# Gated delta rule in two pairs of heads: the block inversion in six PSUM banks, and the order of work around it

## The edit

The levels of a pair now use six banks, three per head: two for the first product of each level and one for the second, which is emptied by one VectorE operation instead of two. Banks 6 and 7 are left for other work: decode products, row turns, outer products and sums of squares. The first pair's decode products come ahead of its levels. Both of the second pair's key products come ahead of the first chain, the scaling of its keys moves from GpSimd to VectorE, and its decode inputs are prepared at the end of the first chain. The first pair's tail is issued between the second pair's levels on each engine, as are the second pair's decode products.

```diff
+        def z_bank(s, hf):
+            return 3 * s + hf
+
+        def xy_bank(s):
+            return 3 * s + 2
+
+        def sum_bank(q):
+            return 6 + q % 2
...
+            def products_16_z(pair):
+                for s, h in heads(pair):
+                    need(pe, level_ready[s], pair, 1)
+                    need(pe, x0_ready[s], pair, 1)
+                    for hf in range(2):
+                        for c in range(4 * hf, 4 * hf + 4):
+                            mm = pe.matmul(ps[:, z_bank(s, hf), (c % 4) * P:(c % 4 + 1) * P], masked_a[pair][s][:, c], inv[s][:, c], start=True, stop=True)
+                        mm.then_inc(z_done[s].sem, 1)
+
+            def products_16_xy(pair):
+                for s, h in heads(pair):
+                    need(pe, y0_ready[s], pair, 1)
+                    for c in range(NBLK):
+                        if c % 4 == 0:
+                            need(pe, z_out[s], pair, c // 4 + 1)
+                        mm = pe.matmul(ps[:, xy_bank(s), c * 64:(c + 1) * 64], z_mat[pair][s][:, c], halves(invT[h][:, c], BASE_LEVEL)[:, :, 1], start=True, stop=True)
+                    mm.then_inc(xy_done[s].sem, 1)
+
+            def products_16_turn(pair):
+                for s, h in heads(pair):
+                    need(pe, xy_out[s], pair, 1)
+                    for hf in range(2):
+                        for c in range(4 * hf, 4 * hf + 4):
+                            mm = pe.transpose(ps[:, z_bank(s, hf), (c % 4) * P:(c % 4 + 1) * P], invT[h][:, c], v.ident[:])
+                        mm.then_inc(t_done[s].sem, 1)
+
...
+            def decayed_keys(pair):
                 for s, h in heads(pair):
-                    need(pe, level_ready[s], pair, 1)
-                    need(pe, x0_ready[s], pair, 1)
-                    for hf in range(2):
-                        for c in range(4 * hf, 4 * hf + 4):
-                            mm = pe.matmul(ps[:, 4 * s + hf, (c % 4) * P:(c % 4 + 1) * P], masked_a[pair][s][:, c], inv[s][:, c], start=True, stop=True)
-                        mm.then_inc(z_done[s].sem, 1)
-                for s, h in heads(pair):
-                    need(pe, y0_ready[s], pair, 1)
-                    for hf in range(2):
-                        need(pe, z_out[s], pair, hf + 1)
-                        zm = z_mat[pair][s]
-                        for c in range(4 * hf, 4 * hf + 4):
-                            at = (c % 4) * P // 2
-                            mm = pe.matmul(ps[:, 4 * s + 2 + hf, at:at + P // 2], zm[:, c], halves(invT[h][:, c], BASE_LEVEL)[:, :, 1], start=True, stop=True)
-                        mm.then_inc(xy_done[s].sem, 1)
-                for s, h in heads(pair):
-                    for hf in range(2):
-                        need(pe, xy_out[s], pair, hf + 1)
-                        for c in range(4 * hf, 4 * hf + 4):
-                            mm = pe.transpose(ps[:, 4 * s + hf, (c % 4) * P:(c % 4 + 1) * P], invT[h][:, c], v.ident[:])
-                        mm.then_inc(t_done[s].sem, 1)
-
-            def invert(pair):
-                products_16(pair)
-                products_32(pair)
-                products_64(pair)
+                    need(pe, xy_out[s], pair, 3)
+                    per_chunk(3 * s, blocks(k_beta[pair][s]), invT[h]).then_inc(w_done[s].sem, 1)
...
                     need(pe, a_ready[0], 1, 1)
-                    keys_keys(1, 1, 3, 6)
+                    keys_queries(1, 0, 2, 6)
...
+                need(pe, delta_ready[s], pair, 1)
+                pe.transpose(ps[0:DEC, 6 + s, 0:P], kq[pair][s][:, :, 0], v.ident[:])
+                pe.transpose(ps[0:DEC, 6 + s, P:2 * P], delta[pair][s], v.ident[:]).then_inc(rows_turned[s].sem, 1)
 
             def outer(pair, s):
                 need(pe, diag_ready[s], pair, 1)
-                need(pe, oc_out[s], pair, NBLK)
-                need(pe, sc_out[s], pair, NBLK)
+                if s:
+                    need(pe, sdec_ready[s - 1], pair, 1)
+                else:
+                    need(pe, rows_out[1], pair, 1)
...
-            def out_squares(pair, s, first, end):
-                for g in range(first, end):
-                    mm = pe.matmul(ps[:, 3 * s + g, 0:GRP], v.ones[:], o_sq[pair][s][:, g * GRP:(g + 1) * GRP], start=True, stop=True)
-                mm.then_inc(osum_done[s].sem, 1)
+            def out_squares(pair, first, end):
+                for q in range(first, end):
+                    s, g = q // NG, q % NG
+                    if g == 0:
+                        need(pe, osq_ready[s], pair, 1)
+                    if q == 0:
+                        need(pe, sdec_ready[1], pair, 1)
+                    if q >= 2:
+                        need(pe, osum_out, pair, q - 1)
+                    pe.matmul(ps[:, sum_bank(q), 0:GRP], v.ones[:], o_sq[pair][s][:, g * GRP:(g + 1) * GRP], start=True, stop=True).then_inc(osum_done.sem, 1)
...
-            for pair in range(PAIRS):
-                for s, h in heads(pair):
-                    need(pe, vb_out[s], pair, 1)
-                    need(pe, kb_out[s], pair, 1)
-                    need(pe, orstd_ready[s], pair, 0)
-                    need(pe, sdec_ready[s], pair, 0)
-                invert(pair)
-                for s, h in heads(pair):
-                    need(pe, xy_out[s], pair, 6)
-                    per_chunk(4 * s, blocks(k_beta[pair][s]), invT[h]).then_inc(w_done[s].sem, 1)
-                if pair == 0:
-                    keys_keys(1, 0, 2, 6)
-                for s, h in heads(pair):
-                    decode_states(pair, s, h)
-                for s, h in heads(pair):
-                    need(pe, w_out_[s], pair, 1)
-                    need(pe, state_zero[s], pair, 1)
-                    need(pe, delta_ready[s], pair, 1)
-                    need(pe, q_ready[s], pair, 1)
-                chain(pair)
-                for s, h in heads(pair):
-                    turn_rows(pair, s)
-                for s, h in heads(pair):
-                    outer(pair, s)
-                for s, h in heads(pair):
-                    need(pe, osq_ready[s], pair, 1)
-                    out_squares(pair, s, 0, 1)
-                for s, h in heads(pair):
-                    need(pe, sdec_ready[s], pair, 1)
-                    out_squares(pair, s, 1, NG)
+            for s, h in heads(0):
+                need(pe, vb_out[s], 0, 1)
+                need(pe, kb_out[s], 0, 1)
+            for s, h in heads(0):
+                decode_states(0, s, h)
+            products_16_z(0)
+            products_16_xy(0)
+            products_16_turn(0)
+            products_32_z(0)
+            products_32_xy(0)
+            products_64_z(0)
+            products_64_xy(0)
+            decayed_keys(0)
+            for s, h in heads(0):
+                need(pe, delta_ready[s], 0, 1)
+            keys_keys(1, 0, 2, 6)
+            keys_keys(1, 1, 3, 2, 3)
+            for s, h in heads(0):
+                need(pe, w_out_[s], 0, 1)
+                need(pe, state_zero[s], 0, 1)
+                need(pe, q_ready[s], 0, 1)
+                need(pe, a_ready[s], 1, 1)
+            chain(0)
+            for s, h in heads(0):
+                need(pe, oc_out[s], 0, NBLK)
+                need(pe, sc_out[s], 0, NBLK)
+                need(pe, vb_out[s], 1, 1)
+                need(pe, kb_out[s], 1, 1)
+            for s in range(PAIR):
+                turn_rows(0, s)
+            products_16_z(1)
+            outer(0, 0)
+            products_16_xy(1)
+            outer(0, 1)
+            products_16_turn(1)
+            out_squares(0, 0, 2)
+            products_32_z(1)
+            out_squares(0, 2, 4)
+            products_32_xy(1)
+            out_squares(0, 4, 6)
+            products_64_z(1)
+            need(pe, osum_out, 1, 0)
+            decode_states(1, 0, 2)
+            products_64_xy(1)
+            decode_states(1, 1, 3)
+            decayed_keys(1)
+            for s, h in heads(1):
+                need(pe, w_out_[s], 1, 1)
+                need(pe, state_zero[s], 1, 1)
+                need(pe, q_ready[s], 1, 1)
+            chain(1)
+            for s in range(PAIR):
+                turn_rows(1, s)
+            for s in range(PAIR):
+                outer(1, s)
+            out_squares(1, 0, PAIR * NG)
...
+            def out_logs(pair, first, end):
+                for q in range(first, end):
+                    s, g = q // NG, q % NG
+                    need(act, osum_done, pair, q + 1)
+                    act.activation(o_rstd[pair][s][:, g * GRP:(g + 1) * GRP], ps[:, sum_bank(q), 0:GRP], ACT.Ln, scale=1.0 / GD, bias=EPS).then_inc(osum_out.sem, 1)
...
+                    out_logs(0, 0, 2)
                 for s, h in heads(pair):
                     for p in range(2):
                         product_out_32(pair, s, p)
                 if pair == 0:
                     decay_exp(1, 0)
+                else:
+                    out_logs(0, 2, 6)
...
```

(205 more changed lines are left out.)

123 lines of the change are left out of this document (34 added, 89 removed).

## The program it belongs to

```python
def gated_delta_chunked(q, k, v, g, beta, s0):
    ...
    decay = jnp.where(lower, jnp.exp(jnp.where(lower, diff, 0.0)), 0.0)
    kk = jnp.einsum('bhnid,bhnjd->bhnij', kc, kc)
    a_mat = jnp.where(strict, bc[..., :, None] * kk * decay, 0.0)
    lhs = a_mat + jnp.eye(c, dtype=f32)
    rhs = jnp.concatenate([vc * bc[..., None], kc * (bc * jnp.exp(gcum))[..., None]], axis=-1)
    sol = lax.linalg.triangular_solve(lhs, rhs, left_side=True, lower=True, unit_diagonal=True)
    u, w = sol[..., :dv], sol[..., dv:]
    qk = jnp.einsum('bhnid,bhnjd->bhnij', qc, kc) * decay
    ...
    def step(s, xs):
        u_i, w_i, qk_i, qd_i, kd_i, gl_i = xs
        v_new = u_i - jnp.einsum('bhcd,bhde->bhce', w_i, s)
        o = jnp.einsum('bhcd,bhde->bhce', qd_i, s) + jnp.einsum('bhij,bhje->bhie', qk_i, v_new)
        s = s * gl_i[..., None, None] + jnp.einsum('bhcd,bhce->bhde', kd_i, v_new)
        return s, o
...
    o = rms_norm(o, gdn_out_norm) * jax.nn.silu(gz.reshape(b, t, GDN_HEADS, GDN_HEAD_DIM).astype(f32))
```

## Where the time went without the edit

| | |
|---|---|
| time, median of 3 runs | 1741.84 us (1739.07 to 1745.44) |
| profiled execution: its time, its span | 1741.76 us, 1740.2 us |
| TensorE busy | 1578.2 us, 91% of the span |
| VectorE, ScalarE, GpSimd busy | 944.7, 663.8, 474.9 us |
| mean granted TensorE clock | 0.937 of full speed |
| delta rule, from the first pair's first levels to the second pair's last output | about 700 to 867 us of the span |

### One profiled run, no edit

One profiled execution on the slowest core, in us unless ns is written; L12 is line 12 of the kernel. 1 busy time (PEld: TensorE's weight loads), 2 busy tenths in 40 slices (PEclk: granted clock), 3 DMA queues, 4 the chain that ended last, 5 costly groups with the idle time before them and its releaser, 6 DMA issues. The chain is left out here.

```text
span 1740.2 us, 29659 instructions
## 1 busy us (share of the span) xinstructions
PE 1578.2 (91%) x10543; PEld 1486.1 (85%) x10543; DVE 944.7 (54%) x1696; ACT 663.8 (38%) x1051; POOL 474.9 (27%) x295
## 2 busy tenths in 40 slices
PE   6998898999899653788799999999999999999997
PEld 6987797787787533777699999999999999999997
DVE  4637749648747857554465444444444446344344
ACT  4424633733553542243443322222222223344444
POOL 3223234223223103040112122222222215344441
PEclk9899999998999866686899999999999999999999
DMA  5343443444344274213153211111111112211112
GB/s 160 90 122 107 126 147 110 123 136 126 90 150 122 73 239 156 99 54 124 30 195 98 62 48 40 44 48 48 48 48 37 48 48 79 85 43 55 44 61 98
DMA packets 223456, 159.39 MB, mean 92 GB/s; under 512 B 32417, under 2 KB 211521, under 8 KB 222416
## 3 DMA queue, kind: packets, MB, share of 16 engines
q1 hardware_dynamic: 177772, 121.26, 22.8%
q10 hardware_dynamic: 45064, 36.68, 6.7%
q0 software_dynamic: 512, 0.07, 0.1%
HBM read 123.68 MB, written 34.46 MB: 91 GB/s over the span
## 5 line engine op out<-in xcount | busy, mean ns | idle before, releaser
L217 PE MATMUL ps<-x_hi,w_hi 128*128 128x344 f32 x1584 | 508.3, 321 | 1.1 <-issue 1.1
L218 PE MATMUL ps<-x_lo,w_hi 128*128 128x344 f32 x1584 | 505.6, 319 | 0.0
L219 PE MATMUL ps<-x_hi,w_lo 128*128 128x344 f32 x1584 | 505.6, 319 | 0.0
L217 PEld LDWEIGHTS ps<-x_hi,w_hi 128*128 128x128 f32 x1584 | 297.7, 188 | 3.0 <-issue 1.4
L219 PEld LDWEIGHTS ps<-x_hi,w_lo 128*128 128x128 f32 x1584 | 298.0, 188 | 0.0
L218 PEld LDWEIGHTS ps<-x_lo,w_hi 128*128 128x128 f32 x1584 | 297.3, 188 | 0.1
L217 PE MATMUL ps<-h_hi,wm_hi 128*128 128x344 f32 x672 | 225.0, 335 | 2.6 <-ACT sqr L1193 1.4
L218 PE MATMUL ps<-h_lo,wm_hi 128*128 128x344 f32 x672 | 216.3, 322 | 0.0
L219 PE MATMUL ps<-h_hi,wm_lo 128*128 128x344 f32 x672 | 215.9, 321 | 0.0
L2526 POOL TENSOR_TENSOR w_lo<-w_raw,w_hi 128x1024 fp32r<-128x1024 f32 x42 | 109.9, 2618 | 371.4 <-ACT w_hi L2694 371.4
L2873 DVE TENSOR_TENSOR x_lo<-ffn_act,x_hi 128x2064 fp32r<-128x2064 f32 x36 | 87.1, 2421 | 122.5 <-ACT x_hi L2749 122.4
(11 more groups left out here) (434 smaller groups left out, 2563.2 us busy)
## 6 DMA issues: line engine op xcount, KB each, us to landing
w_raw<-in_w_up SPq DMA_DIRECT2D x44, 512.0 KB, 3.8
k_past<-in_cache_k SPq DMA_DIRECT2D x256, 64.0 KB, 1.9
v_past<-in_cache_v SPq DMA_DIRECT2D x256, 64.0 KB, 2.0
wm_raw<-in_w_in ACTq DMA_DIRECT2D x28, 512.0 KB, 4.2
w_raw<-in_w_down SPq DMA_DIRECT2D x44, 256.0 KB, 2.8
gdn_scratch<-conv ACTq DMA_DIRECT2D x12, 528.0 KB, 4.6
xT<-x_scratch SPq DMA_DIRECT2D x1, 4128.0 KB, 13.0
x_scratch<-xT SPq DMA_DIRECT2D x8, 516.0 KB
```

Of the source, the lines that this page charges most:

```text
L217: pe.matmul(out, w_hi, a_hi, start=first, stop=False)
L218: pe.matmul(out, w_hi, a_lo, start=False, stop=False)
L219: return pe.matmul(out, w_lo, a_hi, start=False, stop=last)
```

## Forecast, written ahead of the run

No engine was taken as full: TensorE waits in turn for VectorE and ScalarE, with the second pair's levels behind the first tail. Terms -24.5 + 9.5 - 1.5 + 1.5 - 2.5 = -17.5 us give 1724 us, range 1716 to 1735.

## Measured

The kernel now needs 0.5% less time.

The changed kernel takes 1736.03 us (median of 20 executions, 1725.97 to 1743.04), the kernel before 1743.70 us. The ratio is 0.995, with a 95% interval of 0.9936 to 0.9965: about 8 us faster, where 17.5 us were forecast. The executions of the changed kernel lie further apart than those of before (17.1 us against 13.5, where one execution of the kernel before that took 6375.77 us is left aside). The profiled one took 1729.84 us (span 1728.3), which is 6 us under the median, so its trace shows more gain than the median does.

A forecast was written before the change was run, and what follows sets the result against it.

The forecast's parts named there:

- Levels from 769 instead of 793.68 us, 24.5 us earlier: Second pair's levels on TensorE: start once GpSimd has placed their blocks, not after the first pair's tail; 24.5 us gained.
- 9.5 us of the tail's products added to the levels: Second pair's levels: of 13.3 us of first-tail outer products and squares now among them, 9.5 us count as added.
- 1.5 us of waits for the decode products removed: Ahead of the second chain: decode products are moved rather than removed; the net gain is their 1.5 us wait.
- Denser TensorE work lifts the clock, 2.5 us off: TensorE's granted clock, 0.61 to 0.71 in both stretches before: denser work should lift it a little, gaining 2.5 us.
- The last tail loses about 1.5 us by turns in two banks: Second pair's tail: in two banks instead of six, it loses about 1.5 us by turns.
- The rival, a clock that stays low through both chains: Both chains: small woven products keep the clock low, chains lose 24 us, kernel takes 1748 us; no separate chance given.

## Afterwards

### Why the prediction named the right way and twice the gain

The change took 7.7 us off the median (1743.70 to 1736.03 us, ratio 0.995, 0.9936 to 0.9965), where 17.5 us were forecast, a time of 1724 us in a range of 1716 to 1735.

**The main cause of the gain** is the weaving of the first pair's tail into the second pair's levels. With the tail put back in one piece ahead of the levels, and all else left as changed, the kernel took 1749.05 us against 1737.59 us of the changed kernel beside it on the same chip: 11.5 us, more than the whole gain. Some 3.5 of these are the price of two banks for a tail in the open (its TensorE work took 16.8 us against 13.2 before), so about 8 us are an estimate for the order alone.

**Levels from 769 instead of 793.68 us, 24.5 us earlier.** Right: 771.27 us, released by GpSimd's blocks as forecast. Counted from the start of the delta rule, the gain here is 23.2 us in one trace of the changed kernel and 22.6 in the other.

**9.5 us of the tail's products added to the levels, 1.5 us of waits for the decode products removed.** Right in one trace of the changed kernel, where the levels grew by 7.6 us (35.6 to 43.2), and 6 us too small in the other (49.3): one of the two steps that failed. Woven, the levels leave TensorE no idle time up to the first squares, so the clock counts in full: the same 88 records of matmuls took 15.7 us at a granted clock of 0.83 and 21.9 us at 0.58. TensorE idles 2 to 3 us just before, while GpSimd finishes the blocks, and in both traces the levels begin at half clock; in the slower one the clock then fell once more, with no wait before it, and stayed at half for 13 us. The forecast had one clock for the levels. Why it fell again, and in how many executions it does, stays open. With matmuls whose result nobody reads put into the wait the levels took 42.7 us and the kernel 1730.62 us; with these and with six banks for the last tail the same 88 records took 14.2 us at a clock of 1.00.

**Denser TensorE work lifts the clock, 2.5 us off.** The size came out, elsewhere than in the denser levels, whose clock was 0.76 and 0.66 in the two traces against 0.69 before; that is luck in part. The gain is in the second chain: 21.3 to 18.5 us, with a granted clock of 1.00 instead of 0.86. What changed just ahead of it is the order: before, it followed decode products with two columns, which ran at a falling clock; now it follows the 128-wide decayed keys. All six traces with the new order have a chain of 18.5 us and both with the old one 21.3. The order was not changed alone, so that it is the cause is read from the rows and not shown.

**The last tail loses about 1.5 us by turns in two banks.** This is the other step that failed, in both traces. The tail grew by 6.6 us, from 16.6 to 23.2. The kernel before with two banks in its last tail alone lost 5.3 us in the tail and took 1748.62 us, ratio 1.0027 (1.0014 to 1.0041). With six banks put back in the changed kernel the tail is 20.0 us, and with matmuls that nobody reads after the last row turns, and ahead of the levels, as well it is 16.7 us in one trace. So the turns cost 3.2 us, nearly all of it in two waits of 1.47 us, and the other 3.4 us came from the clock: in six banks the outer products took 5.75 us at the lower clock against 3.83 before, and the squares 6.73 against 5.25. The forecast gave no row for its 1.5 us, and had no price for this tail at half clock. Why the clock falls early in this tail stays open: the kernel before has the same wait of 1.6 us ahead of it and kept its clock through nearly all of the outer products.

The terms as measured in the two traces: -23.2 + 7.6 - 2.8 + 6.6, about -11.9 us before rounding, and -22.6 + 13.7 - 2.8 + 6.6 = -5.1 us. The median of -7.7 lies between, as far as two traces can tell: outside these phases the same code took from 1527.9 to 1536.2 us in the eight traces. With six banks in the last tail and unread matmuls in both waits the kernel took 1726.12 us beside 1742.34, ratio 0.9904 (0.9884 to 0.9925), which is near the gain that was forecast; with the six banks alone the ratio was 0.9916 (0.989 to 0.9942), so how much the added matmuls give is not shown by the times. The mechanism was right, two terms were not.

The rival, a clock that stays low through both chains, did not come: both chains ran at a granted clock of 1.00 in the changed kernel.

### What to carry to other kernels

Where a change moves work into the shadow of other work, look also at the copy of that work that stays in the open: here the two banks that let the first tail be woven were also given to the last tail, which had nothing to be woven with, and in the kernel before that part alone cost it 5.3 us. Price a stage on TensorE at both levels of its clock: the same records, behind a wait of 2 to 3 us in both traces, took 15.7 us in one and 21.9 in the other. When the executions of a kernel spread by 1%, take a second trace before explaining the first.

### What the runs showed of the hardware

A TensorE that the trace shows busy all the time can stay at half clock. In the changed kernel, with decode products two columns wide, 64-wide level products and the first decayed keys:

```profile
798.50:808.50 10.00, 10.00 (x63) 9.86 (x63) 3.47 (x13) 2.02 (x3) 0.00 (x0) 0.50 0.01 2
```

The Trainium skill says on the page "TensorE: Matmul & The Clock Gate", section "What's actually happening", that the clock is throttled by default, that activity releases it, and that the point of transition varies from run to run. The trace agrees in that the same kernel ran the first products of its second pair's levels at 0.83 in one trace and at 0.58 in the other; beside that stands the row above, with TensorE busy for 10.00 of 10.00 us at 0.50.

A VectorE copy of 128x8 elements took 2.31 us while GpSimd multiplied 128x1024 tiles in the kernel before, and so did a multiplication of 128x8; with GpSimd's product moved to VectorE, the same copy took 0.17 us. First VectorE and GpSimd of the kernel before, then VectorE of the changed one:

```profile
690.15 2.31 DVE L2243 COPY g_small<-g_ahead 128x8 f32<-128x8 f32 x1
692.44 2.31 DVE L2245 TENSOR_TENSOR g_small<-g_ahead 128x8 f32<-128x8 f32 x1
```

```profile
689.17 5.55 POOL L2138 TENSOR_TENSOR g_beta<-g_qkv,g_beta 128x1024 f32<-128x1024 f32 x2 [12.45 <-DVE g_blk_t L1726]
```

```profile
689.83 0.17 DVE L2295 COPY g_small<-g_ahead 128x8 f32<-128x8 f32 x1
```

The Trainium skill's page "SBUF — State Buffer", section "Terms", calls the port pair of VectorE and GpSimd an exclusive lock, held for a whole instruction. The trace agrees: the multiplication ends at 694.75, GpSimd's second product at 694.72 (5.55 us for two).
